# The intra-chunk score block of an HGRN2 head: 32-row strips replaced by full-width matmuls with two zero-padded key copies

**Profile.** How to read it: one execution, slowest core, us unless ns; L and a number is a source line. 1 busy time by engine, 2 the same in 40 slices (tenths; PEclk the granted TensorE clock), 3 DMA queues, 4 the chain that set the end, 5 groups by cost and what they waited for, 6 DMA issues and landing times.

```text
span 907.3 us, 17399 instructions
## 1 busy us (share of the span) xinstructions
PE 892.5 (98%) x6478; PEld 808.8 (89%) x6478; DVE 655.4 (72%) x1092; ACT 492.6 (54%) x769; POOL 0.2 (0%) x4
## 2 busy tenths in 40 slices
PE   8999999999999999999999999999999999999997
PEld 3578888888899999999999998999998899999996
DVE  3977798888886777766678978876576765555555
ACT  4632576666674655555557444454464664444443
POOL 0000000000000000000000000000000000000000
PEclk9999999999999999999999999999999999999999
DMA  9758844444435355556554643355446366555551
GB/s 339 296 187 284 313 149 140 139 139 139 139 116 202 111 192 194 185 165 201 173 178 139 209 140 123 111 186 182 153 164 210 111 203 208 185 185 185 186 185 47
DMA packets 45583, 160.88 MB, mean 177 GB/s; under 512 B 5216, under 2 KB 6624, under 8 KB 45408
## 3 DMA queue, kind: packets, MB, share of 16 engines
q1 hardware_dynamic: 43488, 156.27, 50.5%
q10 hardware_dynamic: 2048, 3.97, 1.2%
HBM read 159.16 MB, written 1.05 MB: 177 GB/s over the span
## 4 chain that ended last, share of the span: by engine, by line
PE 88%; DVE 4%; DMA 3%; ACT 3%; issue 2%; SPq 0%; DVEq 0%; ACTq 0%
PE bank L429 21%; PE bank L431 21%; PE bank L430 21%; PE bank L495 4%; PE bank L496 4%; PE bank L497 4%; DMA arena<-in_ada 2%; DMA raw<-in_stream 1%; PE bank L1154 1%; DVE arena L1586 1%; ACT w_hi L416 1%; PE bank L1299 1%; PE bank L1279 1%; PE bank L1295 1%; PE bank L1197 1%
## 5 line engine op out<-in xcount | busy, mean ns | idle before, releaser
L423 DVE TENSOR_TENSOR w_lo<-raw,w_hi 128x1024 fp32r<-128x1024 f32 x252 | 304.4, 1223 | 136.0 <-ACT w_hi L416 135.6
L429 PE MATMUL bank<-h_hi,w_hi 128*128 128x256 f32 (+1 forms) x1232 | 369.2, 300 | 2.3 <-DVE w_lo L423 1.4
L430 PE MATMUL bank<-h_lo,w_hi 128*128 128x256 f32 (+1 forms) x1232 | 361.6, 293 | 0.0
L431 PE MATMUL bank<-h_hi,w_lo 128*128 128x256 f32 (+1 forms) x1232 | 361.2, 293 | 0.0
L416 ACT ACTIVATE w_hi<-raw 128x1024 fp32r<-128x1024 f32 x252 | 261.0, 1051 | 134.9 <-PE bank L431 87.5
L429 PEld LDWEIGHTS bank<-h_hi,w_hi 128*128 128x128 f32 x1232 | 231.2, 188 | 12.7 <-issue 2.9
L430 PEld LDWEIGHTS bank<-h_lo,w_hi 128*128 128x128 f32 x1232 | 232.1, 188 | 6.5
L431 PEld LDWEIGHTS bank<-h_hi,w_lo 128*128 128x128 f32 x1232 | 232.5, 189 | 5.9
L429 PE MATMUL bank<-y_hi,w_hi 128*128 128x256 f32 x304 | 86.9, 286 | 0.0
L430 PE MATMUL bank<-y_lo,w_hi 128*128 128x256 f32 x304 | 85.8, 282 | 0.0
L431 PE MATMUL bank<-y_hi,w_lo 128*128 128x256 f32 x304 | 85.3, 281 | 0.0
(11 more groups left out here) (255 smaller groups left out, 1095.1 us busy)
## 6 DMA issues: line engine op xcount, KB each, us to landing
raw<-in_stream SPq DMA_DIRECT2D x252, 512.0 KB, 4.2
arena<-in_ada SPq DMA_DIRECT2D x32, 512.0 KB, 5.1
xres<-in_ada SPq DMA_DIRECT2D x8, 512.0 KB, 3.3
tok<-in_tok SPq DMA_DIRECT2D x3, 512.0 KB, 9.5
con<-in_con ACTq DMA_DIRECT2D x1, 1472.0 KB, 11.2
xres<-in_tok ACTq DMA_DIRECT2D x1, 1024.0 KB, 8.3
out<-arena SPq DMA_DIRECT2D x4, 256.0 KB, 2.1
tok<-in_tok SPq DMA_DIRECT2D x2, 256.0 KB, 11.2
```

Source lines behind the costliest of these rows:

```text
L423: dve.tensor_tensor(w_lo[c.slot][:, :], raw[c.slot][:, :], w_hi[c.slot][:, :].bitcast(F32), ALU.subtract).then_inc(S("split_lo"), 1)
L429: pe.matmul(dst, hi_w, a_hi, start=start, stop=False, skip_group_check=True)
L430: pe.matmul(dst, hi_w, a_lo, start=False, stop=False, skip_group_check=True)
L431: return pe.matmul(dst, lo_w, a_hi, start=False, stop=stop, skip_group_check=True)
```

**Old kernel.**

- median of 3 runs: 909.07 us
- the profiled execution, its time and its span: 909.08 us, 907.3 us
- TensorE busy, granted clock: 892.5 us (98%), 0.997
- VectorE busy: 655.4 us (72%)
- chain that ended last, TensorE's share: 88%
- score matmuls of 32 keys (line 1260): 256 records, median 218 ns
- score matmuls against the other chunk (line 1268): 128 records, median 219 ns
- same column tile of successive heads: 22.3 us apart

**Reference program.**

```python
b = jnp.cumsum(logf, axis=3)                         # within a chunk of 64
b_ref = b[:, :, :, CHUNK // 2:CHUNK // 2 + 1]        # the middle of the chunk
qe = q * jnp.exp(b - b_ref)
ke = k * jnp.exp(b_ref - b)
scores = jnp.einsum('bhnik,bhnjk->bhnij', qe, ke)
mask = jnp.tril(jnp.ones((CHUNK, CHUNK), dtype=bool))
scores = jnp.where(mask, scores, 0.0)
o_intra = jnp.einsum('bhnij,bhnjv->bhniv', scores, v)
```

**Modification.** The four strips of a 128x128 tile become two matmuls. `k_e[0]` holds the keys of the early halves of the chunks, with zeros elsewhere, and is multiplied with all 128 queries; `k_e[1]` holds the late halves, is multiplied with the late queries only, and accumulates onto the first. The product of one chunk's keys with the other chunk's queries is one matmul of 64 rows instead of two of 32. All tiles' own blocks now come first, then all products with the other chunk. VectorE writes `k_e` as two strided half-size products. The clearing of the bank and its semaphore fall away; the two key buffers are cleared once instead.

```diff
@@ -296,7 +296,7 @@
         k_near = part(2 * CH)
         k_d = part(2 * TC)
         qg = [part(2 * T) for _ in range(2)]
-        k_e = part(2 * T)
+        k_e = [part(2 * T), wide[:, 3584:4096]]
         sc_T = part(2 * NB * P)
         k_dT = part((2 + 2 * NB) * P)
         state = part(4 * P)
@@ -389,6 +389,16 @@
 
             at = [d * TC + chunk_of(d, block_at(d, 0), 0) * CH for d in range(2)]
             return x[:, at[0]:at[0] + CH], x[:, at[1]:at[1] + CH]
+
+        def halves(x, late, per=T):
+
+            at = [d * per + HALF * (late if d == 0 else 1 - late) for d in range(2)]
+            first = x[:, at[0]:at[0] + HALF]
+            return bass.AP(first.tensor, first.offset, [list(first.ap[0]), [at[1] - at[0], 2], [CH, NCH], [1, HALF]])
+
+        def late_halves(x, d, b):
+
+            return x[:, d * T + b * P:d * T + b * P + P].rearrange("p (c s t) -> p c s t", c=2, s=2)[:, :, 1 - d, :]
 
         o_bank = psum[7][:, 0:T]
 
@@ -1252,21 +1262,19 @@
                 for d in range(2):
                     for b in range(NB):
                         x = d * T + b * P
-                        for half in range(2):
-                            for c in range(2):
-                                keys = c * CH + half * HALF
-                                late = half != d
-                                seen = slice(x + c * CH + (half * HALF if late else 0), x + c * CH + (half * HALF + HALF if late else CH))
-                                pe.matmul(psum[5][keys:keys + HALF, seen], k_e[:, x + keys:x + keys + HALF], q_e[:, seen],
-                                          start=True, stop=True, skip_group_check=True)
+                        pe.matmul(psum[5][:, x:x + P], k_e[0][:, x:x + P], q_e[:, x:x + P], start=True, stop=False,
+                                  skip_group_check=True)
+                        pe.matmul(late_halves(psum[5], d, b), k_e[1][:, x:x + P], late_halves(q_e, d, b), start=False,
+                                  stop=True, skip_group_check=True)
+                for d in range(2):
+                    for b in range(NB):
                         first, second = chunk_of(d, b, 0), chunk_of(d, b, 1)
+                        row = CH * (first % 2)
+                        y = d * T + second * CH
                         k = d * TC + first * CH
                         near = k_near[:, d * CH:(d + 1) * CH] if b == block_at(d, 0) else k_d[:, k:k + CH]
-                        y = d * T + second * CH
-                        for half in range(2):
-                            row = CH * (first % 2) + half * HALF
-                            last = pe.matmul(psum[5][row:row + HALF, y:y + CH], near[:, half * HALF:half * HALF + HALF],
-                                             q_slots(p, d)[:, b, 1, :], start=True, stop=True, skip_group_check=True)
+                        last = pe.matmul(psum[5][row:row + CH, y:y + CH], near, q_slots(p, d)[:, b, 1, :],
+                                         start=True, stop=True, skip_group_check=True)
                 last.then_inc(S("scores"), 1)
 
             def key_values(h):
@@ -1324,8 +1332,6 @@
                     pe.wait_ge(S("k_far"), h * 2)
                     turn_latent(3)
                     turn_context(4)
-                    if not prev2:
-                        pe.wait_ge(S("scores_cleared"), 1)
                     chunk_scores(1 - u)
                     if prev2:
                         pe.wait_ge(S("o_n"), h - 1)
@@ -1732,7 +1738,8 @@
             move_odd(5)
             dve.wait_ge(S("v_odd"), 3)
             dve.memset(sc_T, 0.0)
-            dve.memset(psum[5][:, :], 0.0).then_inc(S("scores_cleared"), 1)
+            dve.memset(k_e[0], 0.0)
+            dve.memset(k_e[1], 0.0)
             def split2(x):
                 return x.rearrange("p (d t) -> p d t", d=2)
 
@@ -1768,7 +1775,8 @@
                 dve.tensor_tensor(split2(q_e), split2(e_qe), q, ALU.mult)
                 dve.wait_ge(S("exps"), h * 6 + E_KE)
                 dve.wait_ge(S("k"), h + 1)
-                dve.tensor_tensor(split2(k_e), split2(e_ke), split2(k_buf)[:, :, 0:T], ALU.mult)
+                for late in range(2):
+                    dve.tensor_tensor(halves(k_e[late], late), halves(e_ke, late), halves(k_buf, late, TC), ALU.mult)
                 dve.wait_ge(S("exps"), h * 6 + E_KD)
                 dve.tensor_tensor(k_d, e_kd, k_buf, ALU.mult).then_inc(S("k_d"), 1)
                 for d in range(2):
```

**After the run.** Change in run time: +1.0%.

The change makes the kernel slower: 919.05 us, the median of 4 runs (916.34 to 919.61), against 908.79 us, the median of 4 runs, for the kernel before on the same chip. The ratio is 1.0104, with a 95% interval of 1.009 to 1.0117. The profiled execution took 918.26 us and has a span of 916.4 us, 9.1 us more than before.

A forecast was written before the change was run, and what follows sets the result against it. TensorE was taken to bound the head phase: a score block of 2.15 us (0.89 + 0.84 + 0.42) against 0.95 adds 1.2 us a head, 9.6 us for eight, with VectorE hidden. Forecast 918.7 us, range 914.8 to 922.0.

The forecast's parts named there:

- TensorE bounds the heads, so the block is paid in full: Head phase: TensorE runs the heads back to back, so the score block's change is paid once for each of 8 heads.
- Fewer matmuls would not help, because the old strips overlap: Score block: 48 overlapping old pieces took 0.95 us, 20 ns each; 8 of the 12 new matmuls use the whole array without overlap.
- A full-width piece costs 111 ns with 128 columns and 105 ns with few: Score block: pieces with 128x128 weights were priced at 111 ns for 128 columns, 105 ns for one; fewer columns hardly help.
- The sum: Score block: 0.89 + 0.84 + 0.42, together 2.15 us against 0.95; 1.2 us more for each head, 9.6 us for eight.
- The term of the far products: Score block: four 64-wide matmuls, by half the weights, about 8 x 0.053 = 0.42 us; at 105 ns a piece, 13 us in all.
- The rival, that the new pieces overlap too: Score block: 24 new pieces overlap at 20 ns, 0.5 us a head; kernel 3.7 us earlier, at 905.4 us; faster given 0.04.
- All that VectorE and the clearing add is off the path: VectorE: two half-size products add under 0.1 us, hidden by slack; the bank's memset becomes two small ones off the path.

The follow-up runs named there:

- the unchanged kernel: The kernel before with nothing changed, timed against itself: ratio 0.9992 (0.9971 to 1.0012), 800.7 us from the start of the heads to the end.

**Why the prediction was right, and the step that missed.**

The cause of the loss is that TensorE's score block grew from 0.95 to 2.12 us in each of 8 heads. The old 24 matmuls on strips of 32 rows overlapped at 20 ns a piece; the eight new full-width matmuls do not, and each of their two pieces costs 105 to 111 ns, close to the 112 ns at which their 128x128 weights are loaded one after another. With the strips put back, and all the rest of the change kept, the block took 0.88 us, and the stretch from the start of the heads to the end 800.8 us, against 801.1 us before and 810.2 us after.

**TensorE bounds the heads, so the block is paid in full.** Confirmed: TensorE waits for nothing there before or after, and the period of a head went from 22.3 to 23.52 us, by 1.2 us, as much as the block; nothing hid it.

**Fewer matmuls would not help, because the old strips overlap.** Confirmed by an experiment that changed the order alone: the same 24 matmuls, ordered so that neighbours share a row strip, took 1.83 us in place of 0.95, and the kernel 0.9% longer. The Trainium skill, "TensorEngine Tiling (Array Packing)", section Key Properties, says that tiles work independently and that different ones can load weights and multiply in parallel; 20 ns a piece against 55 to 59 ns for neighbours on one strip agrees.

**A full-width piece costs 111 ns with 128 columns and 105 ns with few.** Confirmed by leaving out and by widening. Without the four late matmuls the block fell by 0.84 us, 105 ns a piece, as the sum had it; with twice their columns it grew by 0.06 us. In the trace the loads come every 112 ns whichever matmul they serve, and in the kernel before the sixteen loads of one-column matmuls take 1.80 us (264.74 to 266.54 us), 112 ns each, too. So the 105 ns are no discount for few columns but the edge of a group: the 1.68 us that the prediction divided by sixteen are fifteen times 112 ns, and the 0.06 us by which the late halves fall short of eight times 112 ns stand in the first two matmuls of the block alone. That 8 x 105 ns met the measured 0.84 us is in part luck. The Trainium skill, "TensorE: Matmul & The Clock Gate", section LDWEIGHTS (loading the stationary operand), gives a load as its columns divided by 1.2, in ns: an estimate of 107 ns for 128 columns, which this trace bears out within 5 ns. For 32 columns the same estimate is 27 ns, while narrow pieces on one strip came every 55 to 59 ns; there the load alone does not set the spacing, and what does is not shown.

**The sum.** Full blocks 0.89, late halves 0.84, far products 0.42, together 2.15 us; measured 0.89, 0.84 and 0.39, together 2.12. The term of the far products, those with the other chunk's queries, was 0.03 us too high. The forecast of 9.6 us for eight heads stands beside 9.4 us by the blocks and 9.1 us from the start of the heads to the end; 918.7 us beside 919.05. That the times agree within 0.4 us is luck: the four runs lie between 916.34 and 919.61 us, and the sum left out the term of the last step below.

**The rival, that the new pieces overlap too,** asked for 0.5 us a head. At 105 to 111 ns a piece they show no such overlap.

**All that VectorE and the clearing add is off the path.** For the heads this is confirmed: two half-size products take 0.08 us more than one full one, the slack stayed at 2.9 us, and TensorE never waited. For the clearing it missed. The prediction had one memset become two small ones off the path; each of the two is as large as the old one (128x512, 0.48 us), and ahead of the heads TensorE waits for VectorE right behind them. That wait was 0.28 us with the two memsets of the kernel before, 0.74 us with the three of the kernel after, and 1.37 us with four, when VectorE's part was put alone into the old kernel; that kernel's ratio was 1.0025 (1.0008 to 1.0041), with 800.7 us from the start of the heads on, as in the unchanged kernel. So the change pays about 0.5 us for the clearing, which the prediction put at nothing. In three of the eight profiled executions of all these kernels the chain of waits does not run through the memsets, so it need not be paid each time. The measured medians differ by 10.3 us: 9.4 us are the blocks, about 0.5 us the clearing, and the remaining 0.4 us is less than the scatter of the runs.

**What to carry to other kernels.**

A count of matmuls says little. Price small matmuls by the spacing of their records in the chain of waits: here narrow ones on alternating strips came every 20 ns, full-width ones every 105 to 111 ns whether they had 128 columns, 64 or one. When several small products share a bank, order them so that neighbours use different strips; an order that kept neighbours on one strip took the same block from 0.95 to 1.83 us. And look up where a one-time clearing stands before calling it free: in five of eight profiles here, memsets of 0.48 us each delayed a weight tile that TensorE waited for.

**What was not expected.**

With the strips kept and only the products against the other chunk merged to 64 rows and put last, the block took 0.88 us instead of 0.95: half as many of those matmuls, a gain of 0.07 us a head. The trace does not separate merging from moving.

The stretch ahead of the heads, where transfers bound the kernel, ended between 103.5 and 110.6 us in the eight profiled executions of the kernel before, the kernel after and their variants, and kernels whose head phase took the same time as before stood at ratios of up to 1.0035. A part of that scatter goes with TensorE's granted clock. In one profiled execution of the kernel before, TensorE multiplied the last weight tile ahead of the heads in 3.14 us at a granted clock of 1.00, the level of 2.4 GHz; in another it took 4.35 us at 0.67, so partly at the level of 1.2 GHz, and in that of the kernel after 4.64 us at 0.63. Just before, TensorE had made sixteen one-column matmuls and waited 0.28, 0.28 and 0.74 us. Over whole executions, of 19 runs of the kernel before on one chip, the ten with a mean granted clock of at least 0.999 took 905.36 to 906.66 us and the nine below it 908.28 to 912.54 us. Whether the change makes the lower level more frequent is not shown. Differences of that size were read from the trace of the stretch where the change acts, and not from whole times.
